# Layer 0 projects both forget slots before the normed slots, and the scan's values beside its first steps

## The diff under test

The order of layer 0 becomes QC, GC, FCF, FCB, QB, KVB, IC, and so on: both forget slots are projected third and fourth in the mixed stretch, QB and KVB after them, and IC, the scan's values, takes the place of FCB in the scan's steps -2 and -1. The missing modulation products are spread over one job fewer than the mixed stretch has between its first and last (19 gaps in place of 15). Modulation weights that come after the first forget job may no longer use the ring's fourth place, since the gates are in that memory by then. TensorE waits for the last eviction of IC before the first unit's outputs, and VectorE ends the mixed stretch with the rotation of KVB.

```diff
--- before.py
+++ after.py
@@ -54,7 +54,7 @@
     return [("tok", p, 0) for p in range(2 + ctx)]
 
 
-ORDERS = ((QC, GC, IC, QB, KVB, FCF, FCB, QA, KVA, VD, QD, KD),
+ORDERS = ((QC, GC, FCF, FCB, QB, KVB, IC, QA, KVA, VD, QD, KD),
           (QC, GC, IC, FCF, FCB, QA, KVA, QB, KVB, VD, QD, KD))
 PIECES = 4
 UNITS = 4 * NT
@@ -64,21 +64,21 @@
 
     whole = lambda s: [(("in", l, s, 0), p) for p in slot_parts(l, s)]
     order = ORDERS[l]
-    gate = order.index(FCF)
+    gate = order.index(IC if l == 0 else FCF)
     own = [p for s in order[:gate] for p in whole(s)]
     if l == 0:
         own = own[:2] + own[4:6] + own[2:4] + own[6:]
     forget = whole(FCF)
     extra = [(("mod", n // 24, n % 24, 0), ("mod", n, 0)) for n in range(MOD_FIRST, 24 + EARLY)] if l == 0 else []
-    mixed, n = own[:1], len(own) - 1
+    mixed, n = own[:1], len(own) - 2
     for k, part in enumerate(own[1:]):
         mixed += [part] + extra[k * len(extra) // n:(k + 1) * len(extra) // n]
-    if gate == 3:
+    if l == 0:
+        early = whole(IC)
+    else:
         mixed += forget[:2]
-        early, flow = forget[2:], [p for s in order[gate + 1:] for p in whole(s)]
-    else:
-        mixed += forget
-        early, flow = whole(FCB), [p for s in order[gate + 2:] for p in whole(s)]
+        early = forget[2:]
+    flow = [p for s in order[gate + 1:] for p in whole(s)]
     span = lambda p: 5.8 if p[0] == "tok" else 2.9 if p[2] else 5.45
     total = sum(span(p) for _, p in flow)
     jobs, at = [], 0.0
@@ -89,6 +89,12 @@
         jobs.append((key, part, [int(t / total * (UNITS + 1)) for t in steps]))
         at += span(part)
     return mixed, jobs
+
+
+def ahead_of_gates():
+
+    own = [key for key, _ in mixer_jobs(0)[0]]
+    return own[:own.index(("in", 0, FCF, 0))]
 
 
 def weight_splits(l):
@@ -157,13 +163,14 @@
 def ring_plan():
 
     final = {key: n for n, key in enumerate(USES)}
+    opening = ahead_of_gates()
     places = RING + 1 + ENTRANCE + 1
     holder, count, plan = [None] * places, [0] * places, []
     for n, key in enumerate(STREAM):
         kind, l = key[:2]
         first = kind == "mod" and (l == 0 or key[2] < EARLY)
         inner = kind in ("up", "down") or l > 0 and (kind == "mod" and not first or key in (("in", l, QC, 0), ("in", l, GC, 0)))
-        free = range(1 if inner else 0, RING + 1 if first else RING)
+        free = range(1 if inner else 0, RING + 1 if first and key in opening else RING)
         if kind == "mod" and l == 0 and key[2] < MOD_FIRST:
             free = range(SPARE - 1, 0, -1)
         if kind in ("up", "down") and l == DEPTH - 1 or kind == "mod" and l > 0 and key[2] >= LATE:
@@ -1133,6 +1140,8 @@
                     ahead = int(1 <= i < len(us) and len(here) >= 2)
                     for j, q in here[:ahead]:
                         project(l, j, q)
+                    if i == 1:
+                        pe.wait_ge(job_act, beside[l, -1][-1].after[0])
                     if i >= 1:
                         outputs(us[i - 1])
                     for j, q in here[ahead:]:
@@ -1979,7 +1988,8 @@
                         for i in range(2):
                             g = cg[:, 2 * j.a + i, :]
                             dve.tensor_tensor(g, g, onorm[:, l, :], ALU.mult)
-                assert not pending
+                if pending:
+                    rotate(pending.pop())
 
             def forget(j):
                 lo, hi = (0, SEQ) if j.b == 0 else (SEQ, TOK)
```

## The program it belongs to

```python
mod_x = (s_c @ w_mod[l] + b_mod[l])[:, None, :]
...
px = (h_x * (1.0 + ca_x) + sa_x) @ w_in[l]
pc = (h_c * (1.0 + ca_c) + sa_c) @ w_in[l]
(qa, ka, va, qb, kb, vb, qc, ic, fcf, fcb, gc, qd, kd, vd) = _split_cols(px)
...
def gates(zf, lbd):
    f = lbd + (1.0 - lbd) * jax.nn.sigmoid(zf.astype(f32))
    return _heads(1.0 - f), _heads(jnp.log(f))

for d, (zf_x, zf_c) in enumerate(((zf_fx, zf_fc), (zf_bx, zf_bc))):   # forward, backward
    k_x, lf_x = gates(zf_x, lb[d])
    k_c, lf_c = gates(zf_c, lb[d])
    ...
    s_ctx, o_ctx = _hgrn_scan(q_c, k_c, i_c, lf_c, s0, need_ctx)       # 256 context tokens first
    _, o_lat = _hgrn_scan(q_x, k_x, i_x, lf_x, s_ctx, True)            # then 512 latent tokens
```

## Baseline

| what | before |
|---|---|
| median of 3 runs | 1959.86 us (1958.93 to 1963.39) |
| profiled execution, its own time | 1959.74 us |
| profiled execution, span of the trace | 1957.9 us |
| granted TensorE clock, mean | 0.984 |
| TensorE matmul busy | 1865.0 us (95%) |
| VectorE busy | 1307.4 us (67%) |
| ScalarE busy | 889.0 us (45%) |
| GpSimd busy | 929.8 us (47%) |
| the chain that ended last | PE 70%, DVE 19%, issue 4%, ACT 3%, DMA 2%, POOL 2% |

### Its profile

The page is one execution under the profiler, slowest core; times in us unless marked ns, Lnnn a source line. Parts: engine busy times, 40 slices in busy tenths (PEclk is TensorE's granted clock), DMA queues, the critical chain, the costliest instruction groups (busy, mean ns, idle before and its releaser), DMA issues.

```text
span 1957.9 us, 32562 instructions
## 1 busy us (share of the span) xinstructions
PE 1865.0 (95%) x12406; PEld 1583.4 (81%) x12406; DVE 1307.4 (67%) x2506; ACT 889.0 (45%) x1909; POOL 929.8 (47%) x770
## 2 busy tenths in 40 slices
PE   6899799999999999999999999998999989999997
PEld 4788798867778888888888878898877778888886
DVE  4238999676684977978735263998776858247545
ACT  3224688577533222222343343665567443333542
POOL 3135567121435344554453344666432545765743
PEclk8999899999999999999999999999999999999999
DMA  8563101220111322333222121101130313223321
GB/s 356 216 221 124 41 27 34 74 84 2 44 65 44 130 99 95 108 108 108 87 76 86 54 87 65 66 31 42 50 135 2 130 43 129 105 89 140 119 107 44
DMA packets 29545, 179.38 MB, mean 92 GB/s; under 512 B 3024, under 2 KB 6224, under 8 KB 10320
## 3 DMA queue, kind: packets, MB, share of 16 engines
q1 hardware_dynamic: 26720, 169.18, 23.8%
q10 hardware_dynamic: 2672, 8.13, 1.1%
HBM read 172.05 MB, written 5.24 MB: 91 GB/s over the span
## 4 chain that ended last, share of the span: by engine, by line
PE 70%; DVE 19%; issue 4%; ACT 3%; DMA 2%; POOL 2%; DVEq 0%; SPq 0%; ACTq 0%; POOLq 0%
PE PS L1342 22%; PE PS L1237 19%; PE PS L945 8%; PE PS L939 5%; DVE W L1756 4%; PE PS L1199 3%; PE PS L1175 3%; PE PS L1081 2%; PE PS L1159 2%; DMA WR<-in_weights 2%; DVE W L1754 1%; DVE U L1991 1%; PE PS L1293 1%; PE PS L1165 1%; PE PS L850 1%
## 5 line engine op out<-in xcount | busy, mean ns | idle before, releaser
L1342 PE MATMUL PS<-XH,WS 128*128 128x512 f32 x2016 | 540.3, 355 | 0.9 <-POOL WS L2482 0.9
L1342 PEld LDWEIGHTS PS<-XH,WS 128*128 128x128 f32 x2016 | 358.1, 189 | 54.4 <-POOL WS L2482 1.3
L1342 PE MATMUL PS<-XL,WS 128*128 128x512 f32 x1008 | 356.9, 354 | 0.0
L2482 POOL TENSOR_TENSOR WS<-WR,WS 128x1024 fp32r<-128x1024 f32 x78 | 189.8, 2433 | 260.0 <-ACT WS L1624 260.0
L1692 ACT ACTIVATE W<-PS,PR 128x768 f32<-128x768 f32 (+1 forms) x88 | 78.0, 886 | 416.6 <-PE PS L1342 354.4
L1342 PEld LDWEIGHTS PS<-XL,WS 128*128 128x128 f32 x1008 | 190.7, 189 | 26.3
L2304 DVE SCALAR_TENSOR_TENSOR W<-PS,PR,W 128x511 f32<-128x511 f32 (+1 forms) x132 | 82.9, 656 | 179.7 <-ACT W L1692 179.7
L2415 POOL TENSOR_TENSOR WL<-WR,EU 128x512 fp32r<-128x512 f32 x96 | 131.0, 1392 | 131.1 <-ACT EU L1398 131.1
L945 PE MATMUL PS<-EU,XH 128*128 128x256 f32 x624 | 186.8, 300 | 5.8 <-issue 5.5
L945 PE MATMUL PS<-WL,XH 128*128 128x256 f32 x624 | 179.0, 288 | 0.0
L945 PE MATMUL PS<-EU,HL 128*128 128x256 f32 x624 | 177.2, 288 | 0.0
(11 more groups left out here) (231 smaller groups left out, 4264.8 us busy)
## 6 DMA issues: line engine op xcount, KB each, us to landing
WR<-in_weights SPq DMA_DIRECT2D x115, 1024.0 KB, 4.8
U<-in_weights SPq DMA_DIRECT2D x16, 1024.0 KB, 7.6
H<-in_weights SPq DMA_DIRECT2D x13, 1024.0 KB, 4.8
H<-in_x SPq DMA_DIRECT2D x2, 2048.0 KB, 11.6
U<-in_bias SPq DMA_DIRECT2D x2, 1792.0 KB, 9.8
H<-in_ctx SPq DMA_DIRECT2D x2, 1024.0 KB, 16.1
U<-in_ln_rows ACTq DMA_DIRECT2D x2, 1024.0 KB, 5.4
WR<-in_weights SPq DMA_DIRECT2D x4, 512.0 KB, 3.6
```

Source lines behind the costliest of these rows:

```text
L1342: mm = pe.matmul(PS[u.pos][:, lo:hi], w[:, part, k, :], src[:, k, lo:hi], start=(k == 0 and src is xh3 and part == 0), stop=(k == KT - 1 a ...
L2482: pool.tensor_tensor(ws5[:, u.c % 2, 1], half_slot(u), ws5[:, u.c % 2, 0], ALU.subtract).then_inc(w_low, 1)
```

## On the chip

The edit hardly moved the run time (+0.48%).

The changed kernel takes 1972.38 us (median of 8 runs, 1967.6 to 1978.61), the kernel before 1960.93 us (8 runs, 1958.93 to 1966.1). The ratio is 1.0048, 95% interval [1.0032, 1.0065]: slower by about 9 us, with an interval of 6 to 13 us.

A forecast was written before the change was run, and what follows sets the result against it. TensorE was taken to set the end before and at the start of layer 0's scan. The terms +21 - 9 - 4 gave +8 us, taken as +6 us: 1,966 us, range 1,951 to 1,979.

The forecast's parts named there:

- 21 us of waits: Ahead of layer 0's scan: modulation weights without the fourth place load only after the product before, adding 21 us on TensorE.
- four context halves of forget jobs: Ahead of the scan: each 2.87 us half leaves some 2 us of a weight load uncovered, 8 us for four.
- two gaps that hold two weights: Ahead of the scan: a second weight behind a 1.00 us product waits about 4 us, 8 us for two gaps.
- turns to new projection weights: Ahead of the scan: two turns at about 3 us each, entered in the sum as 5 us.
- The return at the opening: Opening of layer 0: modulation weights spread more thinly, where two in a row had cost 4.9 us; 4 us back.
- The gain in the scan: Scan's start: backward gates leave VectorE's work there, so TensorE's 7.6 us operand wait vanishes; perhaps 9 us in all.
- The total of +8 us, lowered to +6: Whole kernel: +21 - 9 - 4 = +8 us, taken as +6 us since some loads may start earlier than counted.

## Afterwards

### Why the prediction was right in its direction, and what it left out

**The main cause.** The weights stream into a ring of places of 1 MB, three for all and a fourth for some modulation weights. The change takes the fourth away from 15 of the 21 modulation weights that layer 0 still has to load, because the backward gates now lie in that memory. With the projection's weights in two of the three places left, all but one of the 15 can be loaded only after the product of the one before; the other takes the place of a finished projection's weights. TensorE waits 19.8 us for modulation weights, 6.0 us before. With a fourth place in other memory and nothing else changed, the waits fell to 7.5 us and the time from 1972.38 to 1959.95 us, level with the kernel before (ratio 0.9999, interval [0.9988, 1.001]). So the place is worth 12.4 us, about as much as the whole measured loss (9 us by the ratio, 11.4 by the medians). What else the change does about cancels out: with four places TensorE reached the scan 6.6 us later than before, and was 8.9 us faster from there to the first attention product.

**The loss, as forecast and as measured.** The prediction was that one place for the modulation weights would cost 21 us of waits: 8 us at four context halves of forget jobs (their parts for the context tokens), 8 us at two gaps that hold two weights, 5 us at turns to new projection weights (it names about 3 us at each of two turns, which is 6). Measured were 18.2 us: 3.71 and 5.06 us at the two double gaps, close to forecast, and 9.4 us at context halves and turns together, where 13 were forecast. One context half waited 3.83 us, since its load ran beside that of new projection weights and took 6.92 us. The next took no wait, since its job ran at the lower clock behind the wait before it and so covered the load; and the turns cost less where a token job lay beside them (0.26 us at one, 1.6 us at another).

**The return at the opening** was put at 4 us, for a thinner spread of the modulation weights. The waits there fell from 6.0 us to 1.6, by 4.4: as forecast. No run changes the spread alone.

**The gain in the scan** was put at 9 us, from the backward gates that leave VectorE's part of its start. Measured was 9.9 us less from the first score product to the first attention product, 8.0 us of it idle time of TensorE; its longest wait for operands went from 7.6 us to 1.7. With only the gates' arithmetic put back there, a wait of 6.07 us returned, this stretch grew by 12.2 us and the time by 11.5 us. The mechanism holds.

**The step that failed.** The sum took a wait to cost its own length, and it had no other wait ahead of the scan. From 60 us to the first score product its terms gave 21 - 4 = 17 us; the changed kernel was 20.3 us slower there. The waits for modulation weights rose by 13.8 us, 3 us less than forecast. Other waits made 2.2 us, the largest of them 1.4 us for ScalarE ahead of the scan's first scores, and the same jobs kept TensorE busy 4.3 us longer. No term of the prediction held these two. By the granted clock, in slices of 20 us, most of the longer busy time goes to the clock: 0.94 and 0.89 in two slices before, 0.83, 0.91 and 0.91 in three after, which makes 3.4 and 7.0 us as an estimate. So it was partly luck that 17 us came near to 20.3: a term that was too high made up for two that were missing. The trace before had a row from which the price could be read: behind its wait of 4.91 us, a modulation product took 1.94 us in place of 1.07.

The total of +8 us, lowered to +6 for loads that might start earlier, came out low against a ratio of 1.0048 (about 9 us) and medians 11.4 us apart. The lowering had no row behind it. In the kernel before with only the fourth place taken away, the omission was larger: the waits rose by 19.2 us, but the scan started 26.8 us later and the time rose by about 30 us. Behind one of its waits, of 4.94 us, the granted clock was 0.65 for 6.8 us, and a token job took 7.22 us in place of 5.95. The Trainium skill, in "TensorE: Matmul & The Clock Gate", section "HAM oscillation — how this bites in real kernels", describes a loop whose waits for DMA send the array back to the lower clock, so that the products behind each wait start slow. The trace agrees: 7.22 us in place of 5.95.

**What stays open.** At 60 us the changed kernel was already 1.2 us ahead, so for equal work its busy time ahead of the scan grew by some 5.5 us, of which the clock's estimate leaves some 2 us without a shown cause. In the profiled executions 10.4 us of the difference had arisen by the first attention product and 13.1 us by the end of the span. The runs don't tell where the last 2.7 us come from. With the fourth place given back, the kernel was 2.3 us ahead of the kernel before at the first attention product and 0.5 us at the end, so much of this may not belong to the place; the changed kernel's runs lie up to 11 us apart.

### What to carry to other kernels

When a reordering makes memory live earlier, ask which buffer lay in it, and write out for the stretch behind it which places are held and which load waits for which product: a load of 4.8 us with one place left is covered by a job of 5.95 us, but neither by one of 2.87 us nor by a product of 1.00 us. Waits that repeat on the engine that sets the end, with loads that land as fast as ever, point to a missing buffer rather than to bandwidth; here one more 1 MB place took the waits from 19.8 to 7.5 us. The Trainium skill, in "Perfetto Trace Analysis", section "Optimization Strategy", says that the same gap repeating on the engine that should be saturated can mean too little memory for the next tile. The traces agree: 19.8 us in eight waits with three places, 7.5 us in three waits with four. Price a wait on TensorE at more than its length if the work behind it then runs at a lower clock, and read that price from a wait of similar length in the trace. A load that runs beside another costs more as well: 6.92 us here, where the median was 4.8.

### What the runs showed of the hardware

The prediction had no term for the clock. In the kernel before with three places, TensorE waited 4.94 us for one weight; of the next 6.8 us the mean granted clock was 0.65, between the levels of 1.2 GHz (0.5) and 2.4 GHz, and sixteen small products took 1.94 us in place of 1.05. In the changed kernel the 7.7 us behind the wait of 3.83 us had a granted clock of 0.63, and the 6.0 us after those 1.00 again (columns: TensorE, its weight loads, VectorE, ScalarE, GpSimd, granted clock, DMA share, GB/s):

```profile
88.30:96.00 7.70, 7.69 (x58) 5.85 (x58) 0.71 (x4) 0.77 (x2) 2.25 (x2) 0.63 0.38 138
96.00:102.00 6.00, 6.00 (x30) 4.70 (x26) 2.00 (x2) 0.49 (x2) 0.00 (x0) 1.00 0.50 175
```

The lower clock shows as busy time in the profile, not as idle time: TensorE is busy 7.69 of the 7.70 us here, and only the clock's column and the longer products tell that part of it is lost. Behind the shorter waits of 2.12 and 1.61 us in the same kernel, the products took 1.07 us and the granted clock was 1.00.
